# Scaling attention weights by a product with diagonal matrices instead of on GpSimd ahead of the transposition

**Profile.** How to read it: one execution, slowest core, us unless ns; L and a number is a source line. 1 busy time by engine, 2 the same in 40 slices (tenths; PEclk the granted TensorE clock), 3 DMA queues, 4 the chain that set the end, 5 groups by cost and what they waited for, 6 DMA issues and landing times.

```text
span 2265.0 us, 30924 instructions
## 1 busy us (share of the span) xinstructions
PE 2218.3 (98%) x11281; PEld 1767.4 (78%) x11281; DVE 1487.2 (66%) x1963; ACT 1030.3 (45%) x1870; POOL 1109.4 (49%) x704
## 2 busy tenths in 40 slices
PE   9999989899999999999999999999999999999999
PEld 6778867676878888888887776777878888888886
DVE  7865858776497555589548885465685675545745
ACT  5564146675265555543546444342222332225653
POOL 2212135434147666656767320113557885556763
PEclk9999999999999999999999999999999999999999
DMA  4113364335225444765553400012222543348654
GB/s 162 38 38 100 118 183 111 101 111 192 90 78 186 168 154 153 269 193 173 161 162 89 136 29 29 29 47 74 99 75 64 176 170 112 112 143 280 190 167 149
DMA packets 153762, 289.41 MB, mean 128 GB/s; under 512 B 34915, under 2 KB 44387, under 8 KB 153612
## 3 DMA queue, kind: packets, MB, share of 16 engines
q1 hardware_dynamic: 153612, 287.44, 39.0%
HBM read 207.88 MB, written 79.51 MB: 127 GB/s over the span
## 4 chain that ended last, share of the span: by engine, by line
PE 87%; DVE 6%; ACT 2%; issue 2%; DMA 2%; POOL 1%; SPq 0%; DVEq 0%; POOLq 0%; ACTq 0%
PE bank L865 14%; PE bank L861 14%; PE bank L863 14%; PE bank L633 10%; PE bank L637 10%; PE bank L635 10%; PE bank L710 2%; PE bank L927 2%; PE bank L958 2%; PE bank L940 2%; ACT t L1000 1%; DVE t L1417 1%; PE bank L830 1%; PE bank L665 1%; PE bank L848 1%
## 5 line engine op out<-in xcount | busy, mean ns | idle before, releaser
L2071 POOL TENSOR_TENSOR t<-t,t 128x512 fp32r<-128x512 f32 (+1 forms) x539 | 859.4, 1606 | 955.4 <-ACT t L1000 929.2
L1000 ACT ACTIVATE t<-t 128x512 fp32r<-128x512 f32 (+2 forms) x734 | 468.8, 663 | 775.1 <-PE bank L865 344.9
L861 PE MATMUL bank<-t,t 128*128 128x512 f32 x1568 | 614.1, 392 | 6.1 <-DVE t L1795 4.6
L865 PE MATMUL bank<-t,t 128*128 128x512 f32 x1568 | 611.4, 390 | 1.0 <-DVE t L1417 0.9
L863 PE MATMUL bank<-t,t 128*128 128x512 f32 x1568 | 611.2, 390 | 0.9 <-POOL t L2071 0.9
L633 PE MATMUL bank<-t,t 128*128 128x512 f32 x1072 | 429.2, 400 | 0.8 <-ACT t L1000 0.8
L637 PE MATMUL bank<-t,t 128*128 128x512 f32 x1072 | 419.4, 391 | 2.4 <-DVE t L1417 1.9
L635 PE MATMUL bank<-t,t 128*128 128x512 f32 x1072 | 418.3, 390 | 1.5 <-POOL t L2071 1.5
L861 PEld LDWEIGHTS bank<-t,t 128*128 128x128 f32 x1568 | 295.0, 188 | 69.7 <-DVE t L1795 5.0
L863 PEld LDWEIGHTS bank<-t,t 128*128 128x128 f32 x1568 | 295.1, 188 | 64.0 <-POOL t L2071 1.8
L865 PEld LDWEIGHTS bank<-t,t 128*128 128x128 f32 x1568 | 295.0, 188 | 63.6 <-DVE t L1417 2.2
(11 more groups left out here) (248 smaller groups left out, 2463.0 us busy)
## 6 DMA issues: line engine op xcount, KB each, us to landing
t<-in_w SPq DMA_DIRECT2D x87, 512.0 KB, 3.6
hid_scr<-t SPq DMA_DIRECT2D x112, 256.0 KB, 2.1
t<-hid_scr SPq DMA_DIRECT2D x112, 256.0 KB, 2.7
t<-in_wf SPq DMA_DIRECT2D x80, 256.0 KB, 3.3
t<-in_wf SPq DMA_DIRECT2D x36, 512.0 KB, 4.3
g_scr<-t SPq DMA_DIRECT2D x36, 512.0 KB, 2.9
t<-g_scr SPq DMA_DIRECT2D x72, 256.0 KB, 3.6
t<-in_wo SPq DMA_DIRECT2D x24, 512.0 KB, 3.6
```

The lines of the kernel that those rows point to most:

```text
L861: e.matmul(ps, hi, XH, start=start, stop=False)
L865: return e.matmul(ps, hi, XL, start=False, stop=stop)
L1000: return e.activation(out, in_, ACT.Copy, **kw)
L2071: return e.tensor_tensor(out, x, high.bitcast(F32), ALU.subtract)
```

**Old kernel.**

| What | Value |
| --- | --- |
| Median of 3 runs | 2263.84 us (2263.07 to 2267.44) |
| Profiled execution, its own time | 2266.77 us |
| Its span in the profile | 2265.0 us |
| Mean granted TensorE clock | 0.996 |
| TensorE (PE) busy | 2218.3 us, 98% |
| VectorE (DVE) busy | 1487.2 us, 66% |
| GpSimd (POOL) busy | 1109.4 us, 49% |
| ScalarE (ACT) busy | 1030.3 us, 45% |
| Share of the chain that ended last | PE 87%, DVE 6%, ACT 2%, issue 2%, DMA 2%, POOL 1% |

**Reference program.**

```python
def _windowed_gqa(q, k, v, bias, in_window, sink):
    ...
    scores = jnp.einsum("bnqkgd,bnskd->bnkgqs", qb, kb).astype(jnp.float32) * (ATTN_HEAD_DIM ** -0.5)
    scores = scores + bias.reshape(ATTN_KV_HEADS, ATTN_GROUP, BLOCK, 3 * BLOCK)[None, None]
    ...
    probs = jax.nn.softmax(jnp.concatenate([scores, sink_col], axis=-1), axis=-1)[..., :-1]
    out = jnp.einsum("bnkgqs,bnskd->bnqkgd", probs.astype(v.dtype), vb)
    return out.reshape(B, S, ATTN_Q)
```

**Modification.** The GpSimd step `ap` no longer multiplies the weights. It multiplies the identity matrix, repeated for four heads, by the four reciprocals of each row, which gives four diagonal 128x128 matrices in new buffers. `atr` is a matrix product of the unscaled `prob` tile with its diagonal matrix, in place of a transposition. Five waits are changed with it. The planner is told that such a product takes 110 ns on TensorE, as a transposition did.

```diff
--- before.py
+++ after.py
@@ -143,6 +143,8 @@
         m, n = width(a), width(b)
         if a.dtype == F32R:
             self.ns += 13 + max(107.0, n / 2.4)
+        elif "diag" in b.tensor.name:
+            self.ns += 110
         elif a.shape[0] < 128 or m < 128:
             self.ns += 0.83 * m + n / 1.2
         else:
@@ -405,6 +407,7 @@
         first = [dict(P=180, QK=218), dict(EB=208, D=210, T=210, AT=212, TT=214, P=202, QK=216)]
         self.first = [{n: at(kb, [128, 4, 128]) for n, kb in u.items()} for u in first]
         self.bias, self.prob = many(84, 6, 2, [128, 4, 384]), [many(96, 6, 2, [128, 4, 384]), many(208, 6, 2, [128, 4, 384])]
+        self.diag = [[nc.alloc_sbuf_tensor_at(f"diag{o}", [128, 4, 128], F32, offset=BASE + o * KB) for o in x] for x in ((26, 42), (62, 78))]
         self.oF, self.pT = at(180, [128, 8, 4, 128]), many(196, 2, 2, half)
         self.qaB, self.ao = at(200, [128, 4, 128]), at(202, [128, 4, 128])
         self.sm, self.sqg = [at(11.25, [128, 2, 64]), at(220, [128, 2, 64])], at(9, [128, 4, 128])
@@ -835,7 +838,7 @@
         q.wait_ge(done("ap", 0, n), done("ap", 1, n))
         for g in range(2):
             for j in range(4):
-                last = e.transpose(banks[2 + 4 * g][:, 128 * j:128 * j + 128], M.prob[n % 2][g][:, j, 128 * s:128 * s + 128], ident)
+                last = e.matmul(banks[2 + 4 * g][:, 128 * j:128 * j + 128], M.prob[n % 2][g][:, j, 128 * s:128 * s + 128], M.diag[n % 2][g][:, j, :], start=True, stop=True)
         last.then_inc(*tick("atr", n, s))
 
     def apv(n, s):
@@ -1221,7 +1224,7 @@
         copy(M.XH[:, j, HALF[h]], M.yA[:, j, :]).then_inc(*tick("yah", h, j))
 
     def zh(h, j):
-        q.wait_ge(done("zm", h, j), done(*K.mix_free(h, j)))
+        q.wait_ge(done("zm", h, j), done(*K.mix_free(h, j)), *([done("atr", 7, 1)] if (h, j) == (1, 0) else []))
         copy(M.XH[:, 4 + j, HALF[h]], M.yG[j][:, :]).then_inc(*tick("zh", h, j))
 
     def hsq(st, h, m):
@@ -1606,7 +1609,7 @@
         w, b0 = 128 * (s1 - s0), 128 * (n + 2 - s1)
         q.wait_ge(done("aqk", n, j), done("abias", g))
         if n >= 2:
-            q.wait_ge(done("atr", n - 2, K.blocks(n - 2) - 1), done("ap", g, n - 2), done("ae", g, n - 2))
+            q.wait_ge(done("atr", n - 2, K.blocks(n - 2) - 1), done("ae", g, n - 2))
         if n == 1:
             q.wait_ge(*[done("co", x, 0) for x in range(2)], done("sc", 1, 0))
         e.tensor_tensor_reduce(out=M.prob[n % 2][g][:, j, 0:w], in0=banks[2 + 4 * g][:, 0:w], in1=M.bias[g][:, j, b0:b0 + w], scale=1.0, scalar=NEG,
@@ -2111,9 +2114,10 @@
         e.tensor_tensor(M.unit(d, i, "qd")[:, :, :], M.qF[:, :, c], M.unit(d, i, "EB")[:, :, :], ALU.mult).then_inc(*tick("sc", d, i))
 
     def ap(g, n):
-        w, P = 128 * (min(n + 2, 8) - max(n - 1, 0)), M.prob[n % 2][g]
-        q.wait_ge(done("as2", n), done("ae", g, n))
-        e.tensor_tensor(P[:, :, 0:w], P[:, :, 0:w], M.sm[n % 2][:, g, 32:36].unsqueeze(2).broadcast_to([128, 4, w]), ALU.mult).then_inc(*tick("ap", g, n))
+        q.wait_ge(done("as2", n), done("c1"))
+        q.wait_ge(*([done("atr", n - 2, K.blocks(n - 2) - 1)] if n >= 2 else [done(*x) for x in K.p1_x]))
+        one, share = M.C("ident").unsqueeze(1).broadcast_to([128, 4, 128]), M.sm[n % 2][:, g, 32:36].unsqueeze(2).broadcast_to([128, 4, 128])
+        e.tensor_tensor(M.diag[n % 2][g][:, :, :], one, share, ALU.mult).then_inc(*tick("ap", g, n))
 
     def zlo(h, j):
         q.wait_ge(done("zh", h, j), done("zm", h, j), *[done(*x) for x in K.y_low_free(h, 4 + j)])
@@ -2593,7 +2597,7 @@
     def y_low_free(self, h, k):
 
         if h and k == 0:
-            return [("co", 1, 6)]
+            return [("co", 1, 6), ("atr", 7, 1)]
         return [("co", 1, 7)] if k < 2 else [("am", g, 7, 3) for g in range(2)] if k < 5 else [("atr", 6, 2)]
 
     def weight_slot(self, n):
@@ -2602,7 +2606,7 @@
         if n >= LAST:
             return [self.unit_freed(u) for u in self.units(n)]
         got = [("mm", self.bulk.of_tile[n - 3][-1])] if n >= 3 else []
-        return got + ([("co", 0, 7)] if n in (23, 24, 25) else [])
+        return got + ([("co", 0, 7), ("atr", 6, 2)] if n in (23, 24, 25) else [])
 
     def unit(self, n):
```

**Estimate beforehand.** TensorE was taken as the bound between 338 and 530 us, with only 9.9 us idle. Sum: 2263.8 + 20 (added products) - 4.5 (idle time taken back) = 2279.3 us; predicted 2279 us, range 2270 to 2287 us.

**After the run.** The edit cost 1.3% of the run time.

The changed kernel takes 2293.3 us (median of 4 runs, 2290.89 to 2296.78) against 2264.02 us for the kernel before (4 runs, 2263.07 to 2267.44). The ratio is 1.0129, with a 95% interval of 1.0117 to 1.0140: 29 us slower.

A forecast was written before the change was run, and what follows sets the result against it.

The forecast's parts named there:

- through shorter waits and a somewhat different order: In the attention and delta-rule stretch: about 4.5 us taken back out of TensorE's 9.9 us of idle time.
- TensorE bounds the stretch, and a float32 product is two instructions where a transposition is one: 338 to 530 us, TensorE busy 182.09 of 192 us: steps of eight go from 0.87 to 1.78 us, adding about 20 us.
- The gain can only come out of TensorE's idle time, about 4.5 us of it: Between 338 and 530 us: TensorE fills waits with other work, so shorter scalings return only about 4.5 of 9.9 us idle.
- The price of the diagonals: On GpSimd: sixteen 128x512 products at 1376 to 1429 ns take about 22.5 us, replacing 41.0 us of scaling.
- The new waits cost under 1 us: Near 525 us: weight loads and mixing copies that now wait for transpositions should cost under 1 us.
- The strongest way to the other side, 2262 us by latency: Same stretch, latency-bound: 2.7 us back per block, over 20 us for eight; products fall into idle or overlapped time.

**Why the prediction missed the time, and what it had right.**

The forecast was 2279 us, from 2270 to 2287 us; the time was 2293.3 us. The direction was right, the size was half of the measured one.

**Main cause.** Of the 29 us, about 16 to 17 are a new order of steps that the kernel's own planner chose, and about 12 the change itself (16.6 us for products in place of transpositions, less 4.3 us for the shorter GpSimd step). Whoever keeps the change and puts back only the planner's price for the GpSimd step, so that all engines run in the old order, gets 2277.5 us against 2265.2 us before (+12.3 us) instead of 2293.3 us. The kernel before, untouched but run in the new order, takes 2287.4 us (+22 us, of which 5.2 us are waits of TensorE for the long scaling, which only this mixture has). The planner saw a GpSimd step of 1404 ns in place of 3452 ns, and moved attention ahead of the delta rule's last block. Before, one step follows the last product with the values on TensorE; after, fourteen steps of the delta rule do, with waits of 1.26, 1.81, 0.84 and 0.78 us for VectorE and ScalarE among them. TensorE idled 16.4 us in the stretch, against 3.8 us with the same instructions in the old order; 7.7 us of that difference lie before 500 us and 4.9 us in the tail. Busy time, 2.4 us longer, has the rest of the trace's 15 us. So the tail is the smaller part. The larger one is twelve waits before 500 us, none over 2.1 us; that they come with the order is shown by the run in the old order, but which moved step causes which wait was not followed.

**The step that failed.** The prediction took back 4.5 us of TensorE's 9.9 us of idle time "through shorter waits and a somewhat different order". It counted the order as a small gain. It was a loss of 16 to 17 us. The kernel places its steps by a planner out of estimated durations, and one of these durations falls by more than half with the change; the kernel also carries a table of 55 hand-set shifts in the rank of single steps, which the change leaves as it was. That called for a term of its own. The planner's rehearsal, which needs no chip, would even have given its sign: its plan is 13.8 us longer with the new duration (2329.6 against 2315.9 us), where the runs showed 16 to 22 us.

**TensorE bounds the stretch, and a float32 product is two instructions where a transposition is one: right.** The 176 transpositions became 352 instructions, a step of eight went from 0.87 to 1.79 us on the chain (1.78 us forecast), and TensorE's busy time rose by 21.0 us over the program (20 us forecast). The Trainium skill, page "FP8 and Floating Point Precision", section "TensorE Precision Notes", says that true float32 takes four passes through the array; the trace shows only two instructions of 0.11 us each, and does not show passes. The Trainium skill, page "TensorE: Matmul & The Clock Gate", section "Part 4: PE-mode transpose", puts a transposition of 128x128 bfloat16 at about 275 ns in one kernel. The float32 one here has a recorded duration of 273 ns, but eight in a row take 0.87 us, so the duration is no price.

**The gain can only come out of TensorE's idle time, about 4.5 us of it: right in the main in the old order, and there the size was too low.** From the kernel with diagonals and transpositions to the one with products, both in the old order, 20.8 us of added TensorE work lengthened the kernel by 16.6 us, since idle time fell from 8.6 to 3.8 us. The diagonals themselves had taken 4.3 us off, and not all of that was idle time: 2.3 us were, and 1.7 us were busy time at a lower clock. From the kernel before to the whole change in the old order, idle time fell by 7.0 us (10.8 to 3.8 us). The total there is +12.3 us, against +15.5 us in the forecast's sum. The sum was close for this order, which is not the one that the changed kernel runs in.

**The price of the diagonals: right in direction, too high.** The forecast was 22.5 us for sixteen, from products of whole tensors at 1.38 to 1.43 us. They took 17.3 us, 1.10 us each. It hardly mattered, as the shorter GpSimd step returned 4.3 us in the old order. Most of that did not come out of the 1.1 us that TensorE waited ahead of the transpositions: the largest single piece is a wait of 2.90 us for VectorE at a delta-rule product near 450 us, with the clock at half behind it, and it shrank to at most 1.2 us.

**The new waits cost under 1 us: right.** The time from the last delta-rule product to the first product of the feed-forward part is 95.8 us before and 95.1 us after. With diagonals and new waits but transpositions in the old order (the scaling is left out of the result), the kernel is faster than before, at 2260.95 against 2265.23 us.

**The strongest way to the other side, 2262 us by latency: wrong.** It gave each of the eight blocks back 2.7 us for the shorter scaling, over 20 us in all. The measured gain, without the products, is 4.3 us in the old order; in the new, less dense order it is 8.1 us (2287.4 to 2279.3 us), and 5.2 us of waits for the scaling are gone with it. The sum does not fit its own words either: it says that the added products fall into idle time, but 2263.8 - 21.6 us alone would be 2242 us, and 2262 us comes out only with the products' 20 us charged in full.

**What to carry to other kernels.**

Where a program places its own steps, read a changed duration estimate as a change of its own: compare the lists of each engine and the planned end first, and give the order a term in the sum. A shorter estimate for one step can make the plan longer, as it did here by 13.8 us. To price the edit itself, hold the order fixed by leaving that one estimate at its old figure. And to scale rows in the course of a transposition is no free gift in float32: it doubled TensorE's instructions (+16.6 us) to spare GpSimd time that returned 4.3 us.

**What the runs showed of the hardware.**

Idle time of TensorE had a second price here, the clock. In the changed kernel TensorE waited 1.81, 0.84 and 0.78 us between 547 and 554 us, and the granted clock fell to 0.50, which is the level of 1.2 GHz:

```profile
545.00:549.00 4.00, 2.46 (x20) 2.24 (x20) 1.68 (x3) 1.86 (x3) 0.21 (x1) 1.00 1.05 390
549.00:553.00 4.00, 2.75 (x10) 1.63 (x10) 0.52 (x1) 3.49 (x9) 4.00 (x2) 0.85 0.78 243
553.00:557.00 4.00, 3.33 (x16) 3.37 (x16) 2.29 (x3) 3.54 (x6) 1.78 (x3) 0.50 0.67 226
```

(Columns as in the tables of busy time above; the granted clock is the third number from the end.) Pairs of float32 products in that last stretch start 0.43 us apart, where the same lines at full clock start 0.22 us apart (545.31, 545.54, 545.76 us). For eight pairs that is 8 x 0.21 = 1.7 us. The kernel before has such a place too, first the timeline of TensorE, then the busy times:

```profile
442.68 1.16 PE L710 MATMUL bank<-t,t 128*128 128x128 f32 x8
...
452.72 2.08 PE L710 MATMUL bank<-t,t 128*128 128x128 f32 x8 [2.90 <-DVE t L1590]
```

```profile
454.00:456.00 2.00, 2.00 (x23) 1.78 (x24) 1.18 (x6) 2.00 (x7) 0.00 (x0) 0.50 0.04 8
```

After the wait of 2.90 us the granted clock was 0.50 from 454 to 456 us, and eight instructions of 128 columns took 2.08 us, where eight of the same line took 1.16 us at full clock. The Trainium skill, page "TensorE: Matmul & The Clock Gate", section "Part 1: The HAM clock gate", says that the gate has two levels, half and full; the factor of two here agrees.

On GpSimd, in the kernels with diagonals, a 128x512 product of two broadcast operands took 1.06 to 1.10 us, and one of two full tensors 1.32 to 1.36 us. Whether the broadcast or something else makes the difference wasn't tried.
